# Index-query weights split before the decay operations, and column transposes moved into the first mixer body

## What was changed

It only moves instructions; every operation stays. The split of the first index-query piece (`split_head(0, 4)` on ACT, `split_lo_part(0, 4, ...)` on DVE) now follows that of the gate piece directly, and the convolutions of head 0 come later on DVE. The eight copies of `q_index` go from DVE to ACT (`take_index`) and stand between the Exp and Ln of the decay chain, as do the splits of the next two pieces. Into the first body move: the silu of head 0's v, the column transposes, their copy, their Exp and their product; there PE starts the tile of head 1 ahead of the sums and the spread of the delta rule.

```diff
@@ PE, mixer_body
-                if g is not None:
+                first = isinstance(i, int) and i == 1
+                if not first:
                     gdn_sums(g)
                     gdn_spread(g, f)
                 index_pair(i, 0)
                 part(i, 0, 0, 4)
+                if first:
+                    gdn_sums(g)
+                    columns()
+                    part(i, 0, 4, 6)
+                    pe.wait_ge(LV.sem, LV.after("cols01"))
+                    gdn_spread(g, f)
                 index_pair(i, 1)
-                part(i, 0, 4, 6)
+                if not first:
+                    part(i, 0, 4, 6)
@@ PE, ahead of the bodies (the six transposes become columns())
-            pe.wait_ge(LV.sem, LV.after("scan2"))
-            for w in range(2):
...
             pe.wait_ge(drained, INDEX_Q[2] + 8)
-            pe.wait_ge(LV.sem, LV.after("cols01"))
+            def columns():
+                pe.wait_ge(LV.sem, LV.after("scan2"))
...
@@ ACT, ahead of the bodies
             split_head(0, 3)
+            split_head(0, 4)
+
+            def take_index(t):
+                act.wait_ge(products, INDEX_Q[1] + t + 1)
+                act.wait_ge(drained, INDEX_Q[2] + t)
+                nc.scalar.activation(q_index[:, t], ps[:, t % 2, 0:T], ACT.Copy).then_inc(drained, 1)
 
             act.wait_ge(LV.sem, LV.after("shifted"))
             nc.scalar.activation(gb8[:, 1, 0:T], gb8[:, 1, 0:T], ACT.Exp, scale=-1.0).then_inc(LA.sem, 1)
+            take_index(0)
+            take_index(1)
+            split_hi(INDEX_Q[0] // 2 + 1, FULL, 1, INDEX_Q[1] - 1)
             act.wait_ge(LV.sem, LV.after("abs"))
             nc.scalar.activation(gsel[:, 1, 0:T], gsel[:, 1, 0:T], ACT.Exp).then_inc(LA.sem, 1)
+            take_index(2)
+            take_index(3)
+            split_hi(INDEX_Q[0] // 2 + 2, FULL, 0, INDEX_Q[1] + 2, 2)
             act.wait_ge(LA.sem, LA.after("exp"))
             nc.scalar.activation(gsel[:, 1, 0:T], gsel[:, 1, 0:T], ACT.Ln, bias=eps_col[0:HEADS, 1:2]).then_inc(LA.sem, 1)
+            take_index(4)
+            take_index(5)
             nc.scalar.activation(decay8[:, 2:3], decay8[:, 0:1], ACT.Exp).then_inc(LA.sem, 1)
+            take_index(6)
+            take_index(7)
...
             silu(0, 0, None)
             silu(0, 1, None)
-            split_head(0, 4)
-            silu(0, 2, None)
-
-            split_hi(INDEX_Q[0] // 2 + 1, FULL, 1, INDEX_Q[1] - 1)
-            split_hi(INDEX_Q[0] // 2 + 2, FULL, 0, INDEX_Q[1] + 2, 2)
-            act.wait_ge(LV.sem, LV.after("cols01"))
-            nc.scalar.activation(cols[:, 2], cols[:, 0], ACT.Exp).then_inc(LA.sem, 1)
             mixer_body(1, 0, None, None)
@@ ACT, mixer_body (with i == 1)
+                    act.wait_ge(CA.sem, CA.after("silu1", 0))
                     gdn_square(g)
+                    silu(0, 2, None)
...
                     gdn_decayed(g)
+                    act.wait_ge(LV.sem, LV.after("cols01"))
+                    nc.scalar.activation(cols[:, 2], cols[:, 0], ACT.Exp).then_inc(LA.sem, 1)
@@ DVE, ahead of the bodies
             split_lo_part(0, 3, range(4))
-            conv(0, 0, range(4))
+            take_tile(0, 2)
+            split_lo_part(0, 4, range(4))
 
             V.tensor_copy(gsel[:, 0, 0:T], lat[64:64 + HEADS, 7])
             V.tensor_copy(gb8[:, 1, 0:T], lat[32:32 + HEADS, 7]).then_inc(LV.sem, 1)
+            take_tile(0, 3)
...
             V.scalar_tensor_tensor(gsel[:, 1, 0:T], gsel[:, 0, 0:T], -1.0, gsel[:, 0, 0:T], ALU.mult, ALU.min
                                    ).then_inc(LV.sem, 1)
+            conv(0, 0, range(4))
+            split_lo(1, FULL, INDEX_Q[0] + 1)
             dve.wait_ge(LA.sem, LA.after("beta_exp"))
...
             V.reciprocal(gb8[:, 1, 0:T], gb8[:, 1, 0:T]).then_inc(LV.sem, 1)
+            split_lo(0, FULL, INDEX_Q[0] + 2)
+            conv(0, 1, range(4))
             dve.wait_ge(LA.sem, LA.after("ln"))
...
             V.tensor_scalar(widx[0:16, 2], ps[0:16, BK_3, 32:48], w_scale, None, ALU.mult).then_inc(LV.sem, 1)
-            conv(0, 1, range(4))
-
-
-            take_tile(0, 2)
             conv(0, 2, range(4))
-            split_lo_part(0, 4, range(4))
-            take_tile(0, 3)
-            split_lo(1, FULL, INDEX_Q[0] + 1)
-            for t in range(8):
-                if t == 4:
-                    split_lo(0, FULL, INDEX_Q[0] + 2)
-                dve.wait_ge(products, INDEX_Q[1] + t + 1)
-                V.tensor_copy(q_index[:, t], ps[:, t % 2, 0:T]).then_inc(drained, 1)
-            dve.wait_ge(LP_.sem, LP_.after("columns"))
-            V.tensor_copy(cols[:, 0:2]...)
-            dve.wait_ge(LA.sem, LA.after("decayed"))
-            V.tensor_tensor(cols[:, 3], cols[:, 1], cols[:, 2], ALU.mult).then_inc(LV.sem, 1)
+            dve.wait_ge(LV.sem, LV.after("scan2"))
@@ DVE, mixer_body (with i == 1): the copy to cols[:, 0:2] ahead of gdn_kq, the product cols[:, 3] ahead of gdn_rows
```

More of the change, by code:

```diff
@@ L875, in _ @@
                          ).then_inc(products, 1)
-            pe.wait_ge(LV.sem, LV.after("scan2"))
-            for w in range(2):
[L879 to L883, removed]
-            pe.wait_ge(drained, INDEX_Q[2] + 8)
-            pe.wait_ge(LV.sem, LV.after("cols01"))
+            pe.wait_ge(drained, INDEX_Q[2] + 8)
+            def columns():
+                pe.wait_ge(LV.sem, LV.after("scan2"))
+                for w in range(2):
+                    for n in range(NCH):
+                        c0 = (w * NCH + n) * HEADS
+                        last = nc.tensor.transpose(ps[0:CH, BK_2, c0:c0 + HEADS], gb8[:, w, n * CH:(n + 1) * CH],
+                                                   ident[0:HEADS, 0:HEADS])
+                last.then_inc(LP_.sem, 1)
             mixer_body(1, 0, None, None)
@@ L1374, in mixer_body @@
                     split_dsa(d, 1, 4 * P)
+                if isinstance(i, int) and i == 1:
+                    act.wait_ge(CA.sem, CA.after("silu1", 0))
                 if g is not None:
                     gdn_square(g)
+                if isinstance(i, int) and i == 1:
+                    silu(0, 2, None)
                 if d is not None:
@@ L1842, in _ @@
             V.tensor_scalar(widx[0:16, 2], ps[0:16, BK_3, 32:48], w_scale, None, ALU.mult).then_inc(LV.sem, 1)
-            conv(0, 1, range(4))
-            take_tile(0, 2)
             conv(0, 2, range(4))
-            split_lo_part(0, 4, range(4))
-            take_tile(0, 3)
-            split_lo(1, FULL, INDEX_Q[0] + 1)
-            for t in range(8):
-                if t == 4:
-                    split_lo(0, FULL, INDEX_Q[0] + 2)
-                dve.wait_ge(products, INDEX_Q[1] + t + 1)
-                V.tensor_copy(q_index[:, t], ps[:, t % 2, 0:T]).then_inc(drained, 1)
-            dve.wait_ge(LP_.sem, LP_.after("columns"))
-            V.tensor_copy(cols[:, 0:2].rearrange("p a n t -> p (a n t)"), ps[0:CH, BK_2, 0:2 * NCH * HEADS]
-                          ).then_inc(LV.sem, 1)
-            dve.wait_ge(LA.sem, LA.after("decayed"))
-            V.tensor_tensor(cols[:, 3], cols[:, 1], cols[:, 2], ALU.mult).then_inc(LV.sem, 1)
+            dve.wait_ge(LV.sem, LV.after("scan2"))
             def index_pair(i, slot):
@@ L2036, in mixer_body @@
                 if g is not None:
+                    if isinstance(i, int) and i == 1:
+                        dve.wait_ge(LP_.sem, LP_.after("columns"))
+                        V.tensor_copy(cols[:, 0:2].rearrange("p a n t -> p (a n t)"),
+                                      ps[0:CH, BK_2, 0:2 * NCH * HEADS]).then_inc(LV.sem, 1)
+                        dve.wait_ge(LV.sem, LV.after("cols01"))
                     gdn_kq(g)
@@ L2056, in mixer_body @@
                 if g is not None:
+                    if isinstance(i, int) and i == 1:
+                        dve.wait_ge(LA.sem, LA.after("decayed"))
+                        V.tensor_tensor(cols[:, 3], cols[:, 1], cols[:, 2], ALU.mult).then_inc(LV.sem, 1)
+                        dve.wait_ge(LV.sem, LV.after("cols3"))
                     gdn_rows(g)
```

## What the kernel has to compute

```python
u = rmsnorm(h, mix_norm_pre)
c_q, c_kv, k_idx, w_idx, qkv, z, beta_raw, a_raw = split(u @ w_in)
# head group A: sparse attention; an indexer picks the keys
cq = rmsnorm(c_q, q_norm)
q_idx = cq @ w_qidx                       # 512 -> 16 index heads x 64
score = sum_h w_idx[h] * relu(q_idx[h] @ k_idx.T)   # then causal, top-64
# head group B: gated delta rule, 8 heads
q, k, v = silu(causal_conv(qkv))          # 4 taps; q, k l2-normalised per head
beta = sigmoid(beta_raw)
g = -exp(a_log) * softplus(a_raw + dt_bias)   # per position and head
gcum = cumsum(g)                          # within chunks; exp(gcum) enters every matrix of a chunk
o = chunked_delta_rule(q, k, v, beta, gcum)   # chunks in WY form
h = h + rmsnorm(concat(attn, rmsnorm(o) * silu(z)) @ w_out, mix_norm_post)
# then a SwiGLU block, a retention layer and another SwiGLU block
```

## Baseline

| | |
|---|---|
| time, median of 3 runs | 3080.85 us (3080.38 to 3086.14) |
| profiled execution: time / span | 3084.57 us / 3082.8 us |
| mean granted TensorE clock | 0.993 |
| PE busy | 3015.2 us (98%) |
| PEld busy | 2950.5 us (96%) |
| DVE busy | 1723.7 us (56%) |
| ACT busy | 1349.1 us (44%) |
| chain of waits, by engine | PE 91%, DVE 4%, ACT 2%, issue 1%, DMA 1% |

### Its profile

The page is one execution under the profiler, slowest core; times in us unless marked ns, Lnnn a source line. Parts: engine busy times, 40 slices in busy tenths (PEclk is TensorE's granted clock), DMA queues, the critical chain, the costliest instruction groups (busy, mean ns, idle before and its releaser), DMA issues.

```text
span 3082.8 us, 62768 instructions
## 1 busy us (share of the span) xinstructions
PE 3015.2 (98%) x24167; PEld 2950.5 (96%) x24167; DVE 1723.7 (56%) x2483; ACT 1349.1 (44%) x1955; POOL 218.8 (7%) x238
## 2 busy tenths in 40 slices
PE   8899999999999999999999999999999999999997
PEld 7779999989999999999999999999999999999997
DVE  4787665475554455545655555554455555455545
ACT  4445454453333333344444444444344443344343
POOL 0011111020000000001211111110010000000002
PEclk9999999999999999999999999999999999999999
DMA  5213232434445544455344444444544545555454
GB/s 186 96 59 107 82 116 86 154 119 168 177 164 175 180 176 172 174 163 176 140 165 156 157 163 163 157 157 162 190 150 165 189 179 181 193 184 184 179 181 136
DMA packets 77503, 482.52 MB, mean 157 GB/s; under 512 B 8933, under 2 KB 11365, under 8 KB 32624
## 3 DMA queue, kind: packets, MB, share of 16 engines
q1 hardware_dynamic: 77360, 481.21, 44.6%
q0 software_dynamic: 64, 0.21, 0.0%
HBM read 479.29 MB, written 2.10 MB: 156 GB/s over the span
## 4 chain that ended last, share of the span: by engine, by line
PE 91%; DVE 4%; ACT 2%; issue 1%; DMA 1%; POOL 0%; DVEq 0%; POOLq 0%; ACTq 0%; SPq 0%
PE ps L443 91%; DVE w_lo L1662 1%; DVE w_lo L1758 0%; ACT w_hi L1097 0%; PE ps L1031 0%; DVE bias L1881 0%; DVE x_lo L1709 0%; DVE u L1714 0%; DVE conv_acc L1787 0%; DVE r_post L1672 0%; PE ps L653 0%; DVE bias L1895 0%; POOL h L2379 0%; DVE kq L1794 0%; DMA raw<-in_w_latent 0%
## 5 line engine op out<-in xcount | busy, mean ns | idle before, releaser
L443 PE MATMUL ps<-x_hi,w_hi 128*128 128x272 f32 (+1 forms) x4992 | 1461.3, 293 | 15.2 <-DVE w_lo L1662 11.8
L443 PE MATMUL ps<-x_lo,w_hi 128*128 128x272 f32 (+1 forms) x4992 | 1429.1, 286 | 9.1 <-DVE x_lo L1709 9.1
L443 PE MATMUL ps<-x_hi,w_lo 128*128 128x272 f32 (+1 forms) x4992 | 1426.7, 286 | 0.0
L1662 DVE TENSOR_TENSOR w_lo<-raw,w_hi 128x1024 fp32r<-128x1024 f32 (+2 forms) x952 | 1032.2, 1124 | 373.7 <-ACT w_hi L1097 360.2
L1097 ACT ACTIVATE w_hi<-raw 128x1024 fp32r<-128x1024 f32 (+1 forms) x902 | 848.1, 973 | 500.2 <-PE ps L443 397.9
L443 PEld LDWEIGHTS ps<-x_hi,w_hi 128*128 128x128 f32 x4992 | 943.0, 189 | 35.5 <-issue 25.0
L443 PEld LDWEIGHTS ps<-x_lo,w_hi 128*128 128x128 f32 x4992 | 941.4, 189 | 16.8 <-DVE x_lo L1709 13.4
L443 PEld LDWEIGHTS ps<-x_hi,w_lo 128*128 128x128 f32 x4992 | 943.0, 189 | 1.1
L443 PE MATMUL ps<-mid_hi,w_lo 128*128 128x256 f32 (+1 forms) x1920 | 546.9, 285 | 0.0
L443 PE MATMUL ps<-mid_hi,w_hi 128*128 128x256 f32 (+1 forms) x1920 | 546.0, 284 | 0.0
L443 PE MATMUL ps<-mid_lo,w_hi 128*128 128x256 f32 (+1 forms) x1920 | 545.4, 284 | 0.0
(11 more groups left out here) (251 smaller groups left out, 2270.8 us busy)
## 6 DMA issues: line engine op xcount, KB each, us to landing
raw<-in_w_up SPq DMA_DIRECT2D x176, 1024.0 KB, 4.8
raw<-in_w_ret_in SPq DMA_DIRECT2D x96, 1024.0 KB, 4.8
raw<-in_w_down SPq DMA_DIRECT2D x128, 704.0 KB, 4.1
raw<-in_w_heads SPq DMA_DIRECT2D x32, 1024.0 KB, 4.9
raw<-in_w_ret_out SPq DMA_DIRECT2D x32, 1024.0 KB, 4.8
raw<-in_w_mix_early SPq DMA_DIRECT2D x16, 768.0 KB, 4.3
raw<-in_w_latent SPq DMA_DIRECT2D x8, 1024.0 KB, 5.0
raw<-in_w_dsa SPq DMA_DIRECT2D x16, 256.0 KB, 2.6
```

The source lines that it names most:

```text
L443: return nc.tensor.matmul(o, lhs, rhs, start=start, stop=stop)
L1662: V.tensor_tensor(w_lo[:, slot, cut], raw[:, slot, cut], w_hi[:, slot, cut], ALU.subtract).then_inc(lo_ready, count)
```

## A guess before measuring

PE bounds nearly the whole program, but the body follows the chain to the normalised keys. Terms: 9.0 and 0.9 removed, 9.9 - 2.3 - 1.3 = 6.3 us gained; predicted 3074.5 us, range 3070.0 to 3079.0.

## Measured

Run time stayed within half a per cent, down by 0.19%.

| | before | after |
|---|---|---|
| time, median of 20 runs | 3082.35 us (3079.92 to 3087.74) | 3076.52 us (3073.09 to 3080.20) |
| profiled execution: time / span | 3084.57 / 3082.8 us | 3079.10 / 3077.3 us |
| PE busy / DVE busy / ACT busy | 3015.2 / 1723.7 / 1349.1 us | 3015.0 / 1720.5 / 1350.4 us |

The ratio of after to before is 0.9981, with a 95% interval from 0.9975 to 0.9988: 5.8 us less, clear of zero and just short of 0.2%.

The account below looks back on a forecast made before the run.

Parts of the forecast that it names:

- The 9.0 us wait goes: After head 0's gate tile, PE's 9.0 us wait for the low part of the index-query weights disappears, both splits running earlier.
- The slow start behind the wait, 0.9 us: The first 72 index matmuls, slow after PE's wait at granted clock 0.83, get about 0.9 us back.
- New waits among the index tiles, 1.8 and 0.5 us: ACT empties index banks between decay functions: 1.8 us waiting at the fifth copy behind the Ln, 0.5 at the last.
- ACT's chain behind the last copy, 1.3 us more: The silu's table load and the silus follow the last copy, putting some 1.3 us more ahead of the normalised keys.
- I see nothing later that takes it back: Behind the normalised keys nothing reduces the 6.3 us gain; the index scoring that follows is a serial chain moving whole.
- The body follows the keys, and not PE's earlier start: DVE, 18.80 of 20 us busy in the body, can't start head 0's delta rule before the normalised keys are done.
- The way to a slower time: ACT's one queue of copies, splits and table loads delays every index tile pair; body later, about 3087 us; slower 0.07.

## Afterwards

### Why the time fell by 5.8 us and not by more

The main cause of the outcome, 3076.52 us against 3082.35 (ratio 0.9981, 0.9975 to 0.9988): PE no longer stands still for 9.0 us behind the last tile of head 0, and 3.7 us of a 9.2 us gain are given back before the first body is under way, half on ACT's chain and half by PE running at half its clock. These are gains in the traces, counted from the end of the gate tile, the last of head 0. The forecast was 3074.5 us, 6.35 us less than the 3080.85 us then known for the kernel before. That this is near the 5.8 us measured is in part luck, as two errors offset each other: up to the normalised keys the gain was 1.1 us larger than forecast, and behind them 1.9 us were lost where the forecast put nothing. The outcome that it held likeliest, over 0.2% faster (0.52), was just missed at 0.19%.

- **The 9.0 us wait goes.** Right. The first index matmul now follows the last gate matmul without a gap. The forecast put this to the split running early. That is only half of it: with the split alone moved early, PE ran two tiles and then waited 11.8 us for DVE to copy the first of them out of PSUM, and the kernel took 3086.22 us (ratio 1.0012). With the copies alone moved to ACT, the 9.0 us stayed and it took 3085.48 us (1.0006). Neither move gains by itself. They gain together, because both stood in the one in-order queue of DVE, behind the decay chain and the convolutions.
- **The slow start behind the wait, 0.9 us.** Right in kind, 1.1 us: the first 72 index matmuls took 10.65 us before and 9.51 after (103.56 to 113.07 us).
- **New waits among the index tiles, 1.8 and 0.5 us.** Right in place: the Ln and its table load of 1.28 us hold up the fifth copy, whose bank the seventh tile needs, so that PE waits 1.24 us, and the last copy costs 0.49. With these terms the last index tile ended 9.2 us earlier where the forecast's terms up to there make 8.1.
- **ACT's chain behind the last copy, 1.3 us more.** Right: from the last index tile to the normalised keys it took 7.5 us instead of 5.64, 1.9 more, of which 0.4 is the last copy itself, now on ACT (the forecast had 0.5 for the last copy and 1.3 for the rest). The keys came 7.4 us earlier (6.3 forecast).
- **"I see nothing later that takes it back."** Wrong, and this is the step that failed. PE now reaches the body before its operands do and waits 0.49, 0.56 and 1.99 us between 117 and 127 us, with short matmuls in between. Within the longest of these waits the granted clock falls (0.85 from 125 to 126 us, 0.50 from 126 to 132), to the lower of its two levels (1.2 GHz), and from the second index pair (`index_pair(i, 1)`) to the transposes of the keys (`kq`) PE took 7.06 us. That leaves 5.5 us of the 7.4. With seven matmuls of unused result in the 1.99 us wait, and nothing else changed, the clock stayed at 1.00, the stretch took 4.53 us, 8.0 us of gain stood at the transposes and 7.4 at those of the second head, and the kernel took 3073.58 us (ratio 0.9968, 0.9956 to 0.9981). The forecast had counted the low clock that the change removes (0.83 over 100 to 120 us) and not asked whether the new, shorter waits bring it back.
- **The body follows the keys, and not PE's earlier start.** Right only where the clock is full. With the wait filled, so that the clock stayed at 1.00, the second head began 7.4 us earlier, just the gain of the keys. At the lower level PE itself sets the pace, and DVE, which the forecast took for the bound, waits 1.35 us for PE's products of the keys.
- **The columns.** The forecast gave them no term. With the transposes and their copy put back ahead of the body, the transposes of kq came 0.8 us later than with the change and the time (3074.89 us, ratio 0.9973, 0.9964 to 0.9983) shows no loss.
- **The way to a slower time,** ACT holding up every pair of index tiles, didn't come about: ACT held up the seventh tile and the end, 1.7 us in all.

The Trainium skill, on the page "ScalarE: Activation LUTs", section "What ACT_TABLE_LOAD costs", gives about 1283 ns for one load of a table, the same for every set, and 2.66 us for a whole switch with a drain. The trace agrees on the load: each is 1.28 us here, and the three behind the last copy are 3.8 of the 7.5 us to the keys. No drain shows beside it: the first of the three starts at 118.01 us, 0.01 us behind the last copy, and the silu behind it starts at 119.31, so a switch took 1.3 us here.

The Trainium skill's page "TensorE: Matmul & The Clock Gate", section "Part 1: The HAM clock gate", says that PE's clock stands at one of two levels, 1.2 or 2.4 GHz, by how busy the engine has been. The trace agrees: whole windows stand at 0.50 or 1.00, and the values between them are windows in which it changed.

What stays open: whether the run-to-run spread (7 to 8 us in either kernel) hides a further difference behind the mixer. The gain is 5.3 us at the last head and 4.6 at the end of the program by one trace each, and 5.8 by the medians, so traces and times agree only to about 1 us. Not tested apart is the later place of the convolutions on DVE, which the change moves as well: no run moved the split and the copies and left the convolutions where they were. Why the clock stayed full before the change, through waits of 1.19 and 0.94 us, and fell with those of 0.49, 0.56 and 1.99 us, no run separates.

### What to carry to other kernels

When PE waits for one thing in an in-order queue, look at what it needs next from the same queue: taking the first out alone moves the wait to the second (9.0 us became 11.8). After a long wait is removed, list the short ones that take its place and read the granted clock behind them; here the low clock behind waits of up to 2 us took 1.9 us of the gain, and seven matmuls of unused result in the longest wait brought it back. A wait put down to one instruction should be checked in the timeline: twice here the row named a split, and the copy that ended just before PE started was the cause.

### What the runs showed of the hardware that was not expected

The clock fell without any gap longer than 1.99 us: with waits of 0.49, 0.56 and 1.99 us within 9 us, the windows read 0.71 and 0.50, and it was back at 1.00 from 133 us on. Before, waits of 1.19 and 0.94 us at the same place left it at 1.00. Seven f32 matmuls of 128 columns on data of no use, 1.83 us of work, were enough to keep it at 1.00 there.
